# Probabilities times values as three rounded products over pairs of query tiles, in the second attention of a two-block forward pass

### Which function is being tuned?

```python
def gqa_attention(q, k, v):
    ...
    def one_block(q_blk):
        s = jnp.einsum('bqhgd,bkhd->bhgqk', q_blk, k, preferred_element_type=jnp.float32) * (HEAD_DIM ** -0.5)
        p = jax.nn.softmax(s, axis=-1).astype(v.dtype)
        return jnp.einsum('bhgqk,bkhd->bqhgd', p, v)
...
    attn_x = gqa_attention(qx, jnp.concatenate([kx, kc], axis=1), jnp.concatenate([vx, vc], axis=1))
```

### What was edited?

The values are kept as two fp32r parts, `v_hi` and `v_lo`, and so are the transposed probabilities. The value product is done for two query tiles at once (256 columns) as three products for each of the 6 key tiles, in every second step and ahead of the transposes of that step. ScalarE now scales the probabilities after the copy of the tile before; VectorE subtracts the rounded copy from the PSUM banks at the head of its step, and keeps the maximum and the reciprocal. The transposes of a tile wait for the remainder of the tile before.

```diff
             def turn_probs(n):
                 pe.wait_ge(sem("g_probs_ready"), n + 1)
-                pe.wait_ge(*((sem("g_copied"), n) if n else (sem("k_ln"), KVH)))
+                pe.wait_ge(*((sem("g_lowered"), V_PARTS + n) if n else (sem("k_ln"), KVH)))
...
-            def outputs(n):
-                j, t = divmod(n, TT)
-                pe.wait_ge(sem("g_copied"), n + 1)
...
+            def outputs(m):
+                j, two = divmod(m, TT // 2)
+                pe.wait_ge(sem("g_copied"), V_PARTS + 2 * m + 2)
+                pe.wait_ge(sem("g_lowered"), V_PARTS + 2 * m + 2)
...
                 for k in range(KT):
-                    ins_ = nc.tensor.matmul(bank(1)[:, t * P:(t + 1) * P], v_tok[:, k, v], g_probs_t[:, n % 2, k], start=k == 0, stop=k == KT - 1)
+                    nc.tensor.matmul(dst, v_hi[:, k, v], g_turned_hi[:, k], start=k == 0, stop=False)
+                    nc.tensor.matmul(dst, v_lo[:, k, v], g_turned_hi[:, k], start=False, stop=False)
+                    ins_ = nc.tensor.matmul(dst, v_hi[:, k, v], g_turned_lo[:, k], start=False, stop=k == KT - 1)
                 ins_.then_inc(sem("g_o"), 1)
...
+                if n and n % 2 == 0:
+                    outputs(n // 2 - 1)
                 turn_probs(n)
-                if n:
-                    outputs(n - 1)
-            outputs(NQ - 1)
+            outputs(NQ // 2 - 1)
...
+            def scale(n):
+                act.wait_ge(sem("g_divided"), n + 1)
+                act.wait_ge(sem("g_exp"), n + 1)
+                nc.scalar.activation(g_probs[:, n % 2], g_probs[:, n % 2], ACT.Identity, scale=g_rinv[:, n % 2:n % 2 + 1]).then_inc(sem("g_probs_ready"), 1)
...
+            def high_v(part):
+                act.wait_ge(*((sem("gv_projected"), part + 1) if part < 2 else (unit_done, unit("gqa", 0, 1) + 1 + CREDIT)))
+                nc.scalar.activation(v_hi[:, 2 * part:2 * part + 2], bank((6, 7, 3)[part]).rearrange("p (t d) -> p t d", t=2),
+                                     ACT.Copy).then_inc(sem("g_copied"), 1)
...
                 copy_turned(n)
+                if n + 1 < NQ:
+                    scale(n + 1)
...
+            def low_turned(n):
+                dve.wait_ge(sem("g_copied"), V_PARTS + n + 1)
+                half = slice(n % 2 * P, (n % 2 + 1) * P)
+                nc.vector.tensor_tensor(g_turned_lo[:, :, half], ps[:, 6:8].rearrange("p b n -> p (b n)")[:, 0:TA].rearrange("p (k n) -> p k n", n=P),
+                                        g_turned_hi[:, :, half].bitcast(F32), ALU.subtract).then_inc(sem("g_lowered"), 1)
...
-            def scale(n):
+            def divide(n):
                 dve.wait_ge(sem("g_exp"), n + 1)
-                st(nc.vector.reciprocal(g_rinv[:, n % 2:n % 2 + 1], g_rsum[:, n % 2:n % 2 + 1]))
-                st.wait()
-                nc.vector.tensor_scalar(g_probs[:, n % 2], g_probs[:, n % 2], g_rinv[:, n % 2:n % 2 + 1], None,
-                                        ALU.mult).then_inc(sem("g_probs_ready"), 1)
+                nc.vector.reciprocal(g_rinv[:, n % 2:n % 2 + 1], g_rsum[:, n % 2:n % 2 + 1]).then_inc(sem("g_divided"), 1)
...
             for n in range(NQ):
                 j, t = divmod(n, TT)
+                if n:
+                    low_turned(n - 1)
                 if t == 1 and j:
                     low(j - 1)
                 if n + 1 < NQ:
                     top(n + 1)
                 if t == 2 and j + 1 < QH:
                     low_q(j + 1)
                 if n + 1 < NQ:
-                    scale(n + 1)
+                    divide(n + 1)
```

More of the change, by code:

```diff
@@ L331, in _build @@
         ada_loaded = [sem(f"ada_loaded{k}") for k in range(3)]
-        consts_in, rows_in, tokens_in, ready = sem("consts_in"), sem("rows_in"), [sem("tokens_in0"), sem("tokens_in1")], sem("ready")
+        consts_in, rows_in, tokens_in = sem("consts_in"), sem("rows_in"), [sem("tokens_in0"), sem("tokens_in1")]
         stage_done = sem("stage_done")
@@ L2105, in _build @@
         k_feat = r("k_feat", [P, KVH, TA])
-        v_tok = r("v_tok", [P, KT, KVH * HD])
-        p_sq = r("p_sq", [P, TA])
-        p_rstd = r("p_rstd", [P, TA])
+        v_hi, v_lo = r("v_hi", [P, KT, KVH * HD], F32R), at("v_lo", [P, KT, KVH * HD], F32R, norm_v_at)
+        p_sq = at("p_sq", [P, T], F32, norm_sq_at)
+        p_rstd = r("p_rstd", [P, T])
         p_cos = r("p_cos", [P, T])
@@ L2115, in _build @@
         probs_t_at = r.at
-        g_probs_t = r("g_probs_t", [P, 2, KT, P])
+        PAIR = 2 * P
+        g_turned_hi = r("g_turned_hi", [P, KT, PAIR], F32R)
         head_cs = r("head_cs", [P, 2, 2, T])
@@ L2121, in _build @@
         gain_swap = r("gain_swap", [P, 2])
+        g_turned_lo = r("g_turned_lo", [P, KT, PAIR], F32R)
         k_sq = [at(f"k_sq{n}", [P, TA], F32, a) for n, a in enumerate((probs_t_at, probs_at))]
@@ L2175, in _build @@
         split_q_at, split_k_at = (lambda j: j + (1, 2, 3)[min(j, 2)]), (lambda n: 2 * n + 2)
+        V_PARTS = KT // 2
         def pe_gqa(pe):
@@ L2195, in sum_k @@
                 pe.wait_ge(sem("k_squared"), 2 * n + 2)
-                pe.wait_ge(*((sem("k_ln"), n) if n else (sem("gv_taken"), 2)))
+                pe.wait_ge(*((sem("k_ln"), n) if n else (sem("g_lowered"), 2)))
                 nc.tensor.matmul(bank(6), ones[:], k_sq[n][:, 0:T], start=True, stop=True)
@@ L2246, in scores @@
                 if n == 0:
-                    pe.wait_ge(sem("gv_taken"), 3)
+                    pe.wait_ge(sem("g_lowered"), 3)
                 if n == 0:
@@ L2266, in turn_probs @@
                 ins_.then_inc(sem("g_turned"), 1)
-            def outputs(n):
-                j, t = divmod(n, TT)
-                pe.wait_ge(sem("g_copied"), n + 1)
-                if t == 0:
+            def outputs(m):
+                j, two = divmod(m, TT // 2)
+                pe.wait_ge(sem("g_copied"), V_PARTS + 2 * m + 2)
+                pe.wait_ge(sem("g_lowered"), V_PARTS + 2 * m + 2)
+                if two == 0:
                     pe.wait_ge(acc_free[1], ACC0["gqa"][1] + 1 + j + 1)
-                v = slice(j // QPK * HD, (j // QPK + 1) * HD)
+                v, dst = slice(j // QPK * HD, (j // QPK + 1) * HD), bank(1)[:, two * PAIR:(two + 1) * PAIR]
                 for k in range(KT):
-                    ins_ = nc.tensor.matmul(bank(1)[:, t * P:(t + 1) * P], v_tok[:, k, v], g_probs_t[:, n % 2, k], start=k == 0, stop=k == KT - 1)
+                    nc.tensor.matmul(dst, v_hi[:, k, v], g_turned_hi[:, k], start=k == 0, stop=False)
+                    nc.tensor.matmul(dst, v_lo[:, k, v], g_turned_hi[:, k], start=False, stop=False)
+                    ins_ = nc.tensor.matmul(dst, v_hi[:, k, v], g_turned_lo[:, k], start=False, stop=k == KT - 1)
                 ins_.then_inc(sem("g_o"), 1)
@@ L2367, in exp @@
                                      bias=g_nmax[:, n % 2:n % 2 + 1], accum_out=g_rsum[:, n % 2:n % 2 + 1]).then_inc(sem("g_exp"), 1)
+            def scale(n):
+                act.wait_ge(sem("g_divided"), n + 1)
+                act.wait_ge(sem("g_exp"), n + 1)
+                nc.scalar.activation(g_probs[:, n % 2], g_probs[:, n % 2], ACT.Identity, scale=g_rinv[:, n % 2:n % 2 + 1]).then_inc(sem("g_probs_ready"), 1)
             def copy_turned(n):
                 act.wait_ge(sem("g_turned"), n + 1)
-                if n >= 2:
-                    act.wait_ge(sem("g_o"), n - 1)
-                nc.scalar.activation(g_probs_t[:, n % 2].rearrange("p k n -> p (k n)"), ps[:, 6:8].rearrange("p b n -> p (b n)")[:, 0:TA],
+                if n >= 2 and n % 2 == 0:
+                    act.wait_ge(sem("g_o"), n // 2)
+                nc.scalar.activation(g_turned_hi[:, :, n % 2 * P:(n % 2 + 1) * P],
+                                     ps[:, 6:8].rearrange("p b n -> p (b n)")[:, 0:TA].rearrange("p (k n) -> p k n", n=P),
+                                     ACT.Copy).then_inc(sem("g_copied"), 1)
+            def high_v(part):
+                act.wait_ge(*((sem("gv_projected"), part + 1) if part < 2 else (unit_done, unit("gqa", 0, 1) + 1 + CREDIT)))
+                nc.scalar.activation(v_hi[:, 2 * part:2 * part + 2], bank((6, 7, 3)[part]).rearrange("p (t d) -> p t d", t=2),
                                      ACT.Copy).then_inc(sem("g_copied"), 1)
             def high(j):
-                act.wait_ge(sem("g_o"), TT * (j + 1))
+                act.wait_ge(sem("g_o"), TT // 2 * (j + 1))
                 nc.scalar.activation(bh[:, j], bank(1), ACT.Copy).then_inc(sem("g_high"), 1)
@@ L2403, in act_gqa @@
                 split_ahead(act, "gqa", 0, half)
+            for part in range(3):
+                high_v(part)
             take_q(0)
@@ L2414, in act_gqa @@
             exp(0)
+            scale(0)
             for n in range(NQ):
@@ L2491, in take_v @@
             def take_v(part):
-                dve.wait_ge(*((sem("gv_projected"), part + 1) if part < 2 else (unit_done, unit("gqa", 0, 1) + 1 + CREDIT)))
```

(13 more changed lines are left out.)

### Where does the old version spend its time?

One profiled execution on the slowest core, in us unless ns is written; L12 is line 12 of the kernel. 1 busy time (PEld: TensorE's weight loads), 2 busy tenths in 40 slices (PEclk: granted clock), 3 DMA queues, 4 the chain that ended last, 5 costly groups with the idle time before them and its releaser, 6 DMA issues.

```text
span 1731.8 us, 24615 instructions
## 1 busy us (share of the span) xinstructions
PE 1690.8 (98%) x8729; PEld 1381.5 (80%) x8729; DVE 1010.1 (58%) x1568; ACT 831.4 (48%) x1464; POOL 702.9 (41%) x795
## 2 busy tenths in 40 slices
PE   8999999989999999999999999999999999999998
PEld 6878787768686667878888888888888888888887
DVE  5578785697457755376668657787534533222222
ACT  4465665776366654366642454565423331313131
POOL 2634445426451024411124332323245465655554
PEclk9999999999999999999999999999999999999999
DMA  7362624223321002211058521112233233333333
GB/s 223 112 184 86 188 90 122 87 84 87 87 90 39 13 25 76 62 35 28 25 188 269 150 61 38 50 42 57 61 97 90 81 86 97 98 97 97 97 98 109
DMA packets 217149, 160.54 MB, mean 93 GB/s; under 512 B 8333, under 2 KB 190614, under 8 KB 217046
## 3 DMA queue, kind: packets, MB, share of 16 engines
q1 hardware_dynamic: 201758, 125.50, 25.3%
q10 hardware_dynamic: 15288, 33.66, 5.8%
HBM read 156.98 MB, written 2.16 MB: 92 GB/s over the span
## 4 chain that ended last, share of the span: by engine, by line
PE 77%; DVE 7%; ACT 6%; issue 5%; POOL 2%; DMA 1%; ACTq 0%; DVEq 0%; SPq 0%; POOLq 0%
PE ps L666 17%; PE ps L670 17%; PE ps L667 17%; PE ps L3226 3%; PE ps L3229 3%; PE ps L3227 3%; PE ps L2276 2%; POOL wl L616 2%; DVE mod_late L2672 2%; PE ps L2258 2%; PE ps L1683 1%; PE ps L2265 1%; PE ps L2822 1%; DMA ada_late<-w_ada 1%; ACT wh L629 1%
## 5 line engine op out<-in xcount | busy, mean ns | idle before, releaser
L616 POOL TENSOR_TENSOR wl<-raw,wh 128x256 fp32r<-128x256 f32 (+1 forms) x775 | 679.9, 907 | 967.8 <-ACT wh L629 967.8
L666 PE MATMUL ps<-ah,wh 128*128 128x512 f32 (+1 forms) x1144 | 457.4, 400 | 5.1 <-DVE al L794 2.2
L670 PE MATMUL ps<-ah,wl 128*128 128x512 f32 (+1 forms) x1144 | 447.3, 391 | 0.2
L667 PE MATMUL ps<-al,wh 128*128 128x512 f32 (+1 forms) x1144 | 446.3, 390 | 0.0
L629 ACT ACTIVATE wh<-raw 128x1024 fp32r<-128x1024 f32 (+1 forms) x220 | 230.7, 1049 | 300.2 <-PE ps L670 141.7
L666 PEld LDWEIGHTS ps<-ah,wh 128*128 128x128 f32 (+1 forms) x1144 | 214.0, 187 | 58.2 <-issue 7.2
L670 PEld LDWEIGHTS ps<-ah,wl 128*128 128x128 f32 (+1 forms) x1144 | 213.7, 187 | 49.3 <-POOL wl L616 1.9
L667 PEld LDWEIGHTS ps<-al,wh 128*128 128x128 f32 (+1 forms) x1144 | 214.2, 187 | 44.0 <-issue 1.7
L666 PE MATMUL ps<-bh,wh 128*128 128x512 f32 (+1 forms) x332 | 133.3, 402 | 0.7 <-DVE bl L1518 0.5
L670 PE MATMUL ps<-bh,wl 128*128 128x512 f32 (+1 forms) x332 | 129.6, 390 | 0.1
L667 PE MATMUL ps<-bl,wh 128*128 128x512 f32 (+1 forms) x332 | 129.5, 390 | 0.0
(11 more groups left out here) (468 smaller groups left out, 2938.4 us busy)
## 6 DMA issues: line engine op xcount, KB each, us to landing
raw<-w_mlp SPq DMA_DIRECT2D x64, 512.0 KB, 3.9
raw<-w_in SPq DMA_DIRECT2D x52, 512.0 KB, 3.8
raw<-ssm_w_in SPq DMA_DIRECT2D x40, 512.0 KB, 4.1
ada_late<-w_ada ACTq DMA_DIRECT2D x16, 1024.0 KB, 7.9
ada_raw<-w_ada ACTq DMA_DIRECT2D x16, 512.0 KB, 4.7
cum_rows<-cum_saved ACTq DMA_DIRECT2D x16, 512.0 KB, 3.9
raw<-ssm_w_out SPq DMA_DIRECT2D x16, 512.0 KB, 3.3
raw<-mla_w_in SPq DMA_DIRECT2D x11, 512.0 KB, 4.0
```

The source lines that it names most:

```text
L616: nc.gpsimd.tensor_tensor(wl[:, s, part], raw[:, s, part], wh[:, s, part].bitcast(F32), ALU.subtract).then_inc(lo_ready, LOW_PIECES * (par ...
L666: nc.tensor.matmul(dst, w_hi[k], x_hi[k], start=k == 0, stop=False)
L667: nc.tensor.matmul(dst, w_hi[k], x_lo[k], start=False, stop=False)
L670: ins = nc.tensor.matmul(dst, w_lo[k], x_hi[k], start=False, stop=k == n - 1)
```

### How fast was the old version?

| what | number |
|---|---|
| time, median of 3 runs | 1731.2 us (1731.02 to 1736.15) |
| the profiled execution: own time, span | 1733.65 us, 1731.8 us |
| TensorE busy over the span | 1690.8 us (98%) |
| granted TensorE clock, mean of the span | 0.999 |
| window 780 to 800 us: busy time of TensorE, VectorE, ScalarE | 20.00, 13.09, 13.02 us |
| value products of four steps of a head, first starts | 780.32, 784.74, 789.88, 794.99; next head 798.88 us |
| value products of the last head, starts | 866.10, 869.83, 873.57, 877.30 us |
| line 2443, 2444, 2096 (VectorE, behind the last tile of a head), mean of one | 734, 673, 745 ns |
| lines 2347, 2349, 2378 (ScalarE), mean of one | 587, 632, 591 ns |
| line 2511 (VectorE), mean of one | 691 ns |

### What did the forecast say?

The prediction took TensorE to bound the attention before and a chain of handoffs after. Losses of 8 us in six heads, 3 in the last two and 1.3 at the end made about 12 us: 1742 us, range 1729 to 1751.

### Did it help?

New time over old: 1.0127, so slower.

| | time (median) | against the kernel before | profiled span |
|---|---|---|---|
| before | 1733.26 us | | 1731.8 us |
| after | 1755.58 us (1752.2 to 1756.89) | 1.0127 (95% interval 1.0114 to 1.014) | 1755.0 us |

The change costs 22 us. The median before is of four runs here; of the three in the first table it was 1731.2 us. First the page of the kernel after: busy time of each engine, and the chain that ended last by line.

The account below looks back on a forecast made before the run.

Parts of the forecast that it names:

- TensorE saves about 0.6 us a pair: Value product of a tile pair: 18 fp32r products take 2.1 us against 2.68 us before, 9 us saved in 16 pairs.
- a loop of handoffs: Attention: VectorE and ScalarE get tied together, a pair's chain takes 8.3 us, and the last head loses 0.4 us a tile.
- the stretch behind the last tile: Heads with query work: the remainder waits behind query turning and two residual chunks, with TensorE idle about 2 us.
- The sum of 12 us: Whole kernel: 8 us lost in six heads, 3 us in the last two and 1.3 us at the end.
- The heads with query work, forecast at 19.9 us: Six heads: laid out by hand at 19.9 us against 18.56, so 1.3 us lost in each, 8 us.
- A pair of tiles, forecast at 8.3 us: Last head: copy, remainder, maximum, exponential, copy, remainder, product and transposes add to 8.3 us, or 4.15 a tile.
- Two heads and the end: Last two heads lose 3 us; the end loses 1.3 us, where the last product waits for copy and remainder.
- The way to the other side: Attention: slack hides handoffs, TensorE stays the bound, 9 us gained less 2, about 1724 us; faster by over 0.3%: chance 0.13.

### Why the kernel got slower, and where the prediction missed

The main cause is this. For each tile VectorE now has to make the remainder of the transposed probabilities between ScalarE's copy and the next maximum, and TensorE can neither start the product of a pair nor the next transposes without it. With those 32 remainders left out, and the same 18 products a pair on TensorE, the kernel took 1736.35 us, against 1755.58 after and 1733 before. So the remainder and what follows from its place account for 19 of the 22 us. In a head with query work most of the harm is done once, behind the head's last tile: between the end of the transposes at 820.95 us and the product at 828.83 us stand a copy, a remainder, a maximum, an exponential, a square, the rotation of the next queries, two residual chunks and the second remainder.

**That TensorE saves about 0.6 us a pair** was near, a little high. In the kernel without remainders, where TensorE doesn't wait at that point, a product took 2.16 us (825.76 to 827.92 us), against 2 x 1.34 before: 0.5 us, 8 us in all. But these 8 us never reached the end. Even with the remainder gone and the scaling back on VectorE the kernel took 1734.28 us, level with before (ratio 0.9998 to 1.0017), and TensorE idled 0.88 us of each 20 in the middle. Of what keeps them, three pieces can be seen in the kernel without remainders: the scores start 1.5 us later than before, ahead of the attention; TensorE waits 0.57 us a head for the rotation, and a head gains only 0.2 us (18.33 against 18.5); and the last two heads took 28.9 us together instead of 26.5. A likely reason for the last two is the pairing, which bunches the product in every second step; that was not isolated and stays open.

**That the bound moves from TensorE to a loop of handoffs** (copy, remainder, maximum, exponential, copy, remainder, product, transposes) was right for the last two heads, where the whole pair follows it, and in the other heads for the stretch behind the last tile, where the prediction had TensorE idle for about 2 us: it was 0.81 + 1.15 us. Elsewhere in those heads the chain is still on TensorE. Doubling the scores of one tile in each head, inside that stretch, added 8 us of work to TensorE and left the time at 1754.77 us. Taking 12 of the 18 matmuls out of each product gave 16 us back, so the product is on the chain. The same operations with maximum and remainder swapped took 1785.38 us, an estimated 7 to 8 us of that by the lower clock, so the order of VectorE's work counts and not its amount alone.

**The sum of 12 us, the loss that the terms of the heads were added up to, was the step that failed.** At the end of the last head the loss was 25.4 us by the profile (909.46 against 884.02). Behind the attention 2.2 us came back, for a span 23.2 us longer. Another 2 us of the miss is the base: the forecast started from 1731.2 us, the four runs of before give 1733.26. Term by term:

- Ahead of the attention the forecast had no term. The first scores start 1.6 us later (738.88 against 737.26 us), and 1.5 us later in the kernel without remainders. Why wasn't isolated.
- The heads with query work, forecast at 19.9 us: at the full clock they took 20.5. The loss is 2.0 us a head instead of 1.3. The wait behind the last tile had the size forecast; another 0.37 us ahead of the other product of a head was not named, and the saving is 1.0 us a head instead of 1.2. The rest of a head's loss is not resolved. Head 1, which also has the work on the second keys, lost 4.1 us. Heads 0 to 5 lost 15.9 us against 8 forecast, of which 2.9 us are the lower clock.
- A pair of tiles, forecast at 8.3 us by adding operations, took 8.57. Product and transposes took 3.02 us together instead of 2.9 (the transposes were priced at 0.81 us from a row of overlapping durations, and take 0.67), the step into TensorE added 0.14, the exponential took 0.99 instead of 0.90, and the other handoffs 0.02 to 0.03 us each. In the pair where a head ends VectorE also waits 0.35 us for ScalarE's copy of the output, which stands behind the scaling, and takes 0.69 us for its subtraction, and the pair took 9.58 us (copies at 891.13 and 900.71 us). I had left them out. Two heads and the end cost 7.9 us instead of 4.3, of which 0.9 is the lower clock.
- The lower clock of TensorE was not in the sum at all. The timeline of TensorE in the kernel after has the same product at either level:

```profile
762.87 0.36 PE L2281 MATMUL ps<-g_turned_hi,v_hi 128*128 128x256 f32 x1 [1.15 <-DVE g_turned_lo L2523]
...
766.59 0.82 PE L2269 MATMUL ps<-ident,g_probs 128*128 128x128 f32 x6
...
787.86 0.36 PE L2281 MATMUL ps<-g_turned_hi,v_hi 128*128 128x256 f32 x1 [1.16 <-DVE g_turned_lo L2523]
...
790.04 0.82 PE L2269 MATMUL ps<-ident,g_probs 128*128 128x128 f32 x6
```

From product to transposes it is 3.72 us in the first and 2.18 in the second. Three such stretches, at 763, 777 and 907 us, cost about 4 us together (1.5, 1.4 and 0.9, from the same instructions at either level). They belong to the numbers of the heads above. They go with the idle time rather than stand as a cause beside it: the kernel without remainders had no such stretch in its attention.

**The scaling on ScalarE** was left out of the loop in the forecast, and it was not the cost. Put back on VectorE with the remainder in place, it made the kernel 13 us slower (1768.76 us), about 5 of them at the same mean clock; put back with no remainder, 2 us faster. It isn't wholly beside the loop: where a head ends, the copy of the output waits for it. The Trainium skill, "VectorE: DVE Perf Modes", has an fp32 operation with two tensors at the base rate and one with a scalar at twice that rate from SBUF (section "The perf-mode tier table (the rule you actually need)"), as the second tensor takes the port that the faster mode needs (section "Why `tensor_tensor` can't do 2×_2P or 4×"). The traces agree in direction: a scaling took 0.64 us on VectorE before, a remainder of the same 128x768 takes 0.96 now. The change traded VectorE's cheaper operation for its dearer one. That is 0.3 us of busy time a tile, and swapping the order, with no busy time added, cost more.

**The range, 1729 to 1751 us,** was too narrow above. The way to the other side, that slack hides the handoffs and TensorE stays the bound, didn't come about.

### What carries over to other kernels?

When work is taken from an engine that is busy all the time and given to engines that are a third idle, idle share says little: write down which operation each must finish before the next engine may go on, add them round the loop with the per-head extras and the handoffs (0.02 to 0.03 us between VectorE and ScalarE here, 0.14 us into TensorE), and compare with the busy engine's time for one turn. Work that comes once a head counts as well, if a remainder is queued behind it. Cheap tests separate the two bounds: leave the added operation out, swap its place with the same work, or add work to the busy engine where it waits. Taking work from the busy engine doesn't separate them if that work is also in the loop. And where such a loop leaves TensorE idle, its clock may fall, as here for about 4 us, so the forecast needs a term for it.

### What did the runs show of the hardware?

The granted clock of TensorE was 1.00 all through the attention before. After, it fell to 0.50, the 1.2 GHz level, in three stretches. The last stands behind gaps of TensorE of 0.59 us ahead of 902.66 us and 1.99 us ahead of 905.49 us; by windows of one microsecond:

```profile
905.00:906.00 1.00, 0.51 (x4) 1.00 0.00 0
906.00:907.00 1.00, 1.00 (x9) 0.76 0.00 0
907.00:908.00 1.00, 1.00 (x7) 0.50 0.00 0
908.00:909.00 1.00, 1.00 (x5) 0.50 0.00 0
909.00:910.00 1.00, 1.00 (x4) 0.53 0.67 115
910.00:911.00 1.00, 1.00 (x6) 1.00 1.13 340
```

The fall comes while TensorE is working again, not in the gap: 1.00 in the window with the end of the gap, 0.50 in the second full window of work. It is back at 1.00 from 910 us, with TensorE busy from 905.49 us on. A gap of 1.15 us ahead of 762.87 us was followed by a fall, one of 1.16 us at the same step of the next head, ahead of 787.86 us, was not; so the length of one gap doesn't decide it. The Trainium skill, "TensorE: Matmul & The Clock Gate", section "What's actually happening", has the slow level as the default, from which activity releases the engine. This trace agrees so far: it shows 1.00 all through the attention before, where TensorE hardly idles, and after it 0.50 in stretches that begin behind idle time and end with TensorE at work. What exactly made it fall three times in one execution and twice in one with the scores doubled is open.
